# Token table of the expert slots by one-hot products in place of a scatter through memory

### What is the reference?

```python
grp = top_k(softmax(x @ router_group_w + b), 1)         # 1 of 4 groups
p_in, idx_in = top_k(softmax(logits within grp), 2)     # 2 of its 8 experts
expert = grp * 8 + idx_in                               # 640 x 2 pairs, 32 experts
order = argsort(expert)
padded = (counts + 31) // 32 * 32                       # whole blocks of 32 per expert
dest = (cumsum(padded) - padded)[expert] + rank         # the slot of each pair
buf_tok[dest] = token                                   # slot -> token
blk_e = expert of each block of 32 slots
yb = (silu(xb @ wg[e]) * (xb @ wu[e])) @ wd[e]          # xb = x[buf_tok], block by block
out[buf_tok] += yb * gate
```

### What was edited?

The token table is made on the chip. The slot of each pair is split into its block (slot shifted right by 5) and its row in it (the low 5 bits). For each of the ten columns of pairs VectorE builds a one-hot row of the block (76 wide) and one of the row (32 wide), the latter times the token number; ten accumulated products of 128 pairs each give the table of 32 rows x 76 blocks, which is copied to `tok_i`. The scatter, the zeroed table in memory, and the read back are gone. Ranks: the tiles before each tile are summed as they come (`before`), so that ranks and counts are two products of width 192 instead of 40 of width 32. The experts of the first 8 blocks are computed ahead of those of the other 68, which TensorE waits for only at the end of each turn of the loop.

```diff
 # TensorE
-for t in range(NT):
-    for q in range(t + 1):
-        m = matmul(ps[0][:, NE * t:NE * (t + 1)], mask if q == t else ones, ohs[:, q, :], start=q == 0, stop=q == t)
-for q in range(NT):
-    m = matmul(ps[0][:, NE * NT:NE * (NT + 1)], ones, ohs[:, q, :], start=q == 0, stop=q == NT - 1)
-m.then_inc(*S.tick("rank"))
-pe.wait_ge(*s_route.dve.at("eb"))
+matmul(ranks, mask, ohf, start=True, stop=False)
+matmul(ranks, ones, bef, start=False, stop=True).then_inc(*S.tick("rank"))
+pe.wait_ge(*s_route.dve.at("places"))
+for c in range(2 * NT):
+    m = matmul(ps[1][0:BT, 0:NB], in_row[:, c, :], in_block[:, c, :], start=c == 0, stop=c == 2 * NT - 1)
+m.then_inc(*S.tick("table"))
+pe.wait_ge(*s_route.dve.at("eb0"))
...
 # TensorE, end of each turn of the loop over pairs of blocks
+    pe.wait_ge(*s_route.dve.at("eb"))
...
 # GpSimd
-nc.gpsimd.memset(zi, 0); nc.gpsimd.iota(tid, ...)
-pool.wait_ge(tz_out, 16)
-pool.wait_ge(*s_route.dve.at("slots"))
-for t in range(NT):
-    for k in range(2):
-        indirect_dma_start(out=tokd, out_offset=slot_i[:, t, k:k + 1], in_=tid[:, t:t + 1]).then_inc(tok_out, 16)
-pool.wait_ge(tok_in, 16)
 pool.wait_ge(h2_out, 16 * NT)
-pool.wait_ge(*s_route.dve.at("pend"))
+pool.wait_ge(*s_route.dve.at("tok"))
...
 # ScalarE
-act.wait_ge(tok_out, 16 * 2 * NT)
-act.dma_start(tok_i, tokd.rearrange("(b s) o -> s (b o)", s=BT)).then_inc(tok_in, 16)
...
 # VectorE, in each router tile
+then(tensor_tensor(before[:, it + 1, :], before[:, it, :], ohs[:, it, :], ALU.add))
...
 # VectorE, after the slots
+then(tensor_scalar(block_i, slots, 5, None, ALU.arith_shift_right))
+then(tensor_scalar(row_i, slots, BT - 1, None, ALU.bitwise_and))
+then(tensor_copy(block_f, block_i))
+then(tensor_copy(row_f, row_i))
+then(tensor_tensor(in_block, block_iota, b3(block_f, NB), ALU.is_equal))
+then(tensor_tensor(in_row, row_iota, b3(row_f, BT), ALU.is_equal))
+then(tensor_tensor(by_token, by_token, b3(token, 2 * BT), ALU.mult), "places")
 then(tensor_copy(pend_i, pend), "pend")
-then(tensor_tensor(big_block, pend, b3(block_iota, NE), ALU.is_le))
-then(tensor_reduce(ebf, big_block, AX.X, ALU.add))
-then(tensor_copy(eb_i, ebf), "eb")
+FIRST = 8
+for b0, b1 in ((0, FIRST), (FIRST, NB)):
+    then(tensor_tensor(big_block[:, b0:b1, :], pend, b3(block_iota[b0:b1], NE), ALU.is_le))
+    then(tensor_reduce(ebf[:, b0:b1], big_block[:, b0:b1, :], AX.X, ALU.add))
+    then(tensor_copy(eb_i[:, b0:b1], ebf[:, b0:b1]), "eb" if b0 else "eb0")
+    if b0 == 0:
+        dve.wait_ge(*s_route.pe.at("table"))
+        then(tensor_copy(tok_i, ps[1][0:BT, 0:NB]), "tok")
```

More of the change, by code:

```diff
@@ L47 @@
 BIG = 1e30
-T_ID, T_SEL, T_SUM, T_ONE, T_BLK, T_MASK, T_LVL, T_EYE, T_HEAD, T_IOTA, T_BIOTA, T_THR, T_EXP, T_END = (
-    0, 128, 384, 388, 516, 644, 1668, 2436, 2500, 2502, 2506, 2506 + NB, 2506 + NB + THRS, 2506 + NB + THRS + NE)
+T_ID, T_SEL, T_SUM, T_ONE, T_BLK, T_MASK, T_LVL, T_EYE, T_HEAD, T_IOTA, T_BIOTA, T_THR, T_EXP, T_TOK, T_END = (
+    0, 128, 384, 388, 516, 644, 1668, 2436, 2500, 2502, 2506, 2506 + NB, 2506 + NB + THRS, 2506 + NB + THRS + NE, 2506 + NB + THRS + NE + NT)
 KQ = 4
@@ L84, in shape_tables @@
     t[:, T_EXP:T_EXP + NE] = np.arange(NE)
+    t[:, T_TOK:T_TOK + NT] = j + P * np.arange(NT)
     return t
@@ L216, in program @@
         oh = scr[:, 0, 0:2 * NT * NE].rearrange("p (k t e) -> p k t e", k=2, t=NT)
[L217 to L222, removed]
+        ohs = scr[:, 1, 0:(NT + 1) * NE].rearrange("p (t e) -> p t e", e=NE)
+        before = scr[:, 1, (NT + 1) * NE:2 * (NT + 1) * NE].rearrange("p (t e) -> p t e", e=NE)
+        gates = scr[:, 1, 384:394].rearrange("p (t k) -> p t k", k=2)
+        slot_f = scr[:, 1, 400:410].rearrange("p (t k) -> p t k", k=2)
+        cnt, nblk, pend, base = scr[:, 1, 416:448], scr[:, 1, 448:480], scr[:, 1, 480:512], scr[:, 1, 512:544]
+        block_f, row_f = scr[:, 1, 544:554], scr[:, 1, 560:570]
+        gi = sb("gi", [P, 2 * NT + NT + NB + NE + NB + 2 + 8 + 20], I32)
         zeros = scr[:, 2, 0:256]
-        slot_i, tid = gi[:, 0:10].rearrange("p (t k) -> p t k", k=2), gi[:, 10:15]
+        slot_i = gi[:, 0:10].rearrange("p (t k) -> p t k", k=2)
+        block_i, row_i = gi[:, 25 + 2 * NB + NE:35 + 2 * NB + NE], gi[:, 35 + 2 * NB + NE:45 + 2 * NB + NE]
         eb_i, pend_i, tok_i = gi[:, 15:15 + NB], gi[:, 15 + NB:15 + NB + NE], gi[0:BT, 15 + NB + NE:15 + 2 * NB + NE]
         idx_u, mi8 = gi[0:BT, 15 + 2 * NB + NE:17 + 2 * NB + NE], gi[:, 17 + 2 * NB + NE:25 + 2 * NB + NE]
-        zi = cw[0:NB, :, :].rearrange("p a b -> p (a b)").bitcast(I32)
         fmf, modf = flat(fm[:, :, :]), modk[:, :, :, :].rearrange("p c b n -> p (c b n)")
@@ L239, in program @@
         big_count, big_block = modf[:, 0:NE * THRS].rearrange("p (e m) -> p e m", m=THRS), modf[:, 4 * D:4 * D + NB * NE].rearrange("p (b e) -> p b e", e=NE)
-        ebf = modf[:, D:D + NB]
+        ebf, slotm = modf[:, D:D + NB], modf[:, 2 * D + 512:2 * D + 512 + NT * NE].rearrange("p (t e) -> p t e", e=NE)
+        in_block = modf[:, D + 128:D + 128 + 2 * NT * NB].rearrange("p (c b) -> p c b", b=NB)
+        in_row = modf[:, 2 * D:2 * D + 2 * NT * BT].rearrange("p (c s) -> p c s", s=BT)
         h2d = nc.dram_tensor("h2_rows", (TOK, D), F32).ap()
-        tokd = nc.dram_tensor("slot_token", (NB * BT, 1), I32).ap()
         yd = nc.dram_tensor("expert_rows", (NB * BT, D), F32).ap()
@@ L267, in program @@
         norm2_in, router_in = sem("norm2_in"), sem("router_in")
-        wout_in, cst_in, h2_out, tz_out, tok_out, tok_in = (sem(n) for n in ("wout_in", "cst_in", "h2_out", "tz_out", "tok_out", "tok_in"))
+        wout_in, cst_in, h2_out = (sem(n) for n in ("wout_in", "cst_in", "h2_out"))
         fin_in = sem("fin_in")
@@ L421, in _ @@
             sp.dma_start(x[:, 1:, :], A["x_sample"][0].rearrange("(t p) d -> p t d", p=P)).then_inc(x_again, 16)
-            sp.wait_ge(*s_route.pool.at("zi"))
-            sp.dma_start(tokd.rearrange("(b s) o -> b (s o)", b=NB), zi[:, 0:BT]).then_inc(tz_out, 16)
             w_dram = [A[n].rearrange("l e (p k) n -> p (l e) (k n)", p=P) for n in ("expert_gate", "expert_up")]
@@ L1033, in _ @@
             pe.wait_ge(*s_tail.dve.at("last", NT - 1))
-            for t in range(NT):
-                for q in range(t + 1):
-                    m = nc.tensor.matmul(ps[0][:, NE * t:NE * (t + 1)], tab[:, T_MASK + 2 * P:T_MASK + 3 * P] if q == t else ones, ohs[:, q, :], start=q == 0, stop=q == t)
-            for q in range(NT):
-                m = nc.tensor.matmul(ps[0][:, NE * NT:NE * (NT + 1)], ones, ohs[:, q, :], start=q == 0, stop=q == NT - 1)
-            m.then_inc(*S.tick("rank"))
-            pe.wait_ge(*s_route.dve.at("eb"))
+            ranks, ohf, bef = ps[0][:, 0:NE * (NT + 1)], ohs.rearrange("p t e -> p (t e)"), before.rearrange("p t e -> p (t e)")
+            nc.tensor.matmul(ranks, tab[:, T_MASK + 2 * P:T_MASK + 3 * P], ohf, start=True, stop=False)
+            nc.tensor.matmul(ranks, ones, bef, start=False, stop=True).then_inc(*S.tick("rank"))
+            pe.wait_ge(*s_route.dve.at("places"))
+            for c in range(2 * NT):
+                m = nc.tensor.matmul(ps[1][0:BT, 0:NB], in_row[:, c, :], in_block[:, c, :], start=c == 0, stop=c == 2 * NT - 1)
+            m.then_inc(*S.tick("table"))
+            pe.wait_ge(*s_route.dve.at("eb0"))
             def rows_pe(p, k0, k1):
@@ L1215, in _ @@
                 slot_pool(it)
[L1216 to L1219, removed]
-            pool.wait_ge(tz_out, 16)
-            pool.wait_ge(*S.so_far())
-            pool.wait_ge(*s_route.dve.at("slots"))
-            for t in range(NT):
-                for k in range(2):
-                    nc.gpsimd.indirect_dma_start(out=tokd, out_offset=bass.IndirectOffsetOnAxis(ap=slot_i[:, t, k:k + 1], axis=0),
-                                                 in_=tid[:, t:t + 1], in_offset=None).then_inc(tok_out, 16)
-            pool.wait_ge(tok_in, 16)
             pool.wait_ge(h2_out, 16 * NT)
-            pool.wait_ge(*s_route.dve.at("pend"))
+            pool.wait_ge(*s_route.dve.at("tok"))
             n_blocks = pool.value_load(pend_i[0:1, NE - 1:NE], min_val=1, max_val=2 * PAIRS - 1)
@@ L2065, in _ @@
             b3 = lambda ap, n: ap.unsqueeze(2).to_broadcast([P, ap.shape[-1], n])
-            ohd, ohsd, gad = scr[:, 0, :], scr[:, 1, 0:NT * NE], scr[:, 1, 2 * NT * NE:2 * NT * NE + 2 * NT]
+            ohd, ohsd, gad = scr[:, 0, :], scr[:, 1, 0:NT * NE], scr[:, 1, 384:394]
             dve.sem_inc(*s_mix.dve.open())
@@ L2156, in tail_dve @@
                 then(nc.vector.tensor_tensor(ohsd[:, bass.ds(it * NE, NE)], ohd[:, bass.ds(it * NE, NE)], ohd[:, bass.ds(it * NE + NT * NE, NE)], ALU.add))
+                then(nc.vector.tensor_tensor(before[:, it + 1, :], before[:, it, :], ohs[:, it, :], ALU.add))
                 dve.wait_ge(*s_tail.act.at("e2", it))
@@ L2164, in _ @@
             mix_dve(0)
+            nc.vector.memset(ohs[:, NT, :], 0.0).then_inc(*s_route.dve.tick())
```

(23 more changed lines are left out.)

### What did one profiled run look like?

One profiled execution on the slowest core, in us unless ns is written; L12 is line 12 of the kernel. 1 busy time (PEld: TensorE's weight loads), 2 busy tenths in 40 slices (PEclk: granted clock), 3 DMA queues, 4 the chain that ended last, 5 costly groups with the idle time before them and its releaser, 6 DMA issues.

```text
span 1899.9 us, 47999 instructions
## 1 busy us (share of the span) xinstructions
PE 1464.2 (77%) x19752; PEld 1085.1 (57%) x19753; DVE 742.3 (39%) x1820; ACT 600.1 (32%) x1439; POOL 242.7 (13%) x425
## 2 busy tenths in 40 slices
PE   4989999969998489889996567626878767667880
PEld 2655566458877377777775334325656645445660
DVE  3000160136654477677775455221222212111226
ACT  3000124745554455555553121201212202111223
POOL 1000000021110432223220000021111101000112
PEclk9999998979999799999998678758989978777995
DMA  9433407000000000000001201525896999999984
GB/s 354 113 116 132 147 2 266 33 12 24 2 2 2 6 2 2 2 11 3 2 21 66 102 12 35 203 72 182 342 406 245 359 409 401 408 408 402 397 319 171
DMA packets 90006, 294.10 MB, mean 155 GB/s; under 512 B 23351, under 2 KB 36407, under 8 KB 81562
## 3 DMA queue, kind: packets, MB, share of 16 engines
q1 hardware_dynamic: 80350, 272.56, 37.7%
q0 software_dynamic: 4496, 12.72, 2.0%
q10 hardware_dynamic: 5040, 7.09, 1.1%
HBM read 269.28 MB, written 23.08 MB: 154 GB/s over the span
## 4 chain that ended last, share of the span: by engine, by line
PE 32%; DMA 15%; DVE 10%; issue 4%; ACT 2%; POOL 1%; DVEq 0%; SPq 0%; POOLq 0%; ACTq 0%
PE ps L1061 8%; DMA ring<-in_expert_up 7%; PE ps L1012 4%; PE ps L1073 4%; DMA fm<-in_expert_up 4%; PE ps L603 3%; PE ps L612 2%; PE ps L818 2%; PE ps L1044 2%; DMA hT<-in_expert_down 2%; PE ps L856 1%; DMA x<-in_x_sample 1%; DVE ring L1806 1%; PE ps L1021 1%; PE ps L866 1%
## 5 line engine op out<-in xcount | busy, mean ns | idle before, releaser
L527 PE MATMUL ps<-hT,ring 128*128 128x320 f32 x704 | 197.6, 441 | 8.4 <-ACT hT L1284 5.5
L527 PEld LDWEIGHTS ps<-hT,ring 128*128 128x128 f32 x704 | 135.6, 194 | 76.0 <-issue 18.7
L1371 ACT COPY ring<-ps 64x256 f32<-64x256 f32 x300 | 109.9, 366 | 191.3 <-PE ps L603 187.6
L1651 ACT ACT_TABLE_LOAD x54 | 69.3, 1283 | 293.4 <-DVE vz L2219 293.3
L1061 PE MATMUL ps<-fm,vz 128*32 128x128 f32 x3456 | 121.2, 305 | 52.4 <-DMA fm<-in_expert_gate 19.1
L1061 PE MATMUL ps<-ring,vz 128*32 128x128 f32 x3456 | 116.2, 298 | 57.2 <-issue 28.0
L2219 DVE COPY vz<-ps 32x256 f32<-32x256 f32 x216 | 90.3, 418 | 149.2 <-PE ps L1073 144.2
L1061 PEld LDWEIGHTS ps<-fm,vz 128*32 128x32 f32 x3456 | 108.3, 123 | 70.4 <-issue 23.7
L1061 PEld LDWEIGHTS ps<-ring,vz 128*32 128x32 f32 x3456 | 105.4, 121 | 74.3 <-issue 37.8
L1806 DVE COPY_PREDICATED ring<-tab,ps 128x256 f32<-128x256 int32 x150 | 66.8, 446 | 172.4 <-PE ps L612 172.4
L2211 DVE TENSOR_TENSOR vz<-vz,ps 128x128 f32<-128x128 f32 x54 | 15.6, 288 | 278.1 <-PE ps L1061 230.7
(11 more groups left out here) (363 smaller groups left out, 2417.3 us busy)
## 6 DMA issues: line engine op xcount, KB each, us to landing
fm<-in_expert_gate SPq DMA_DIRECT2D x16, 2048.0 KB, 17.2
fm<-in_expert_up SPq DMA_DIRECT2D x16, 2048.0 KB, 21.8
hT<-in_expert_down SPq DMA_DIRECT2D x16, 2048.0 KB, 23.5
ring<-in_expert_gate SPq DMA_DIRECT2D x16, 2048.0 KB, 17.0
ring<-in_expert_up SPq DMA_DIRECT2D x16, 2048.0 KB, 21.1
fm<-in_expert_down SPq DMA_DIRECT2D x16, 2048.0 KB, 23.6
x<-in_ada_w SPq DMA_DIRECT2D x8, 2048.0 KB, 11.1
ring<-in_w_in SPq DMA_DIRECT2D x7, 2048.0 KB, 8.2
```

Of the source, the lines that this page charges most:

```text
L527: m = nc.tensor.matmul(ps[2 * (job % 2) + g][:, 0:HALF], ring[:, u, k, P * ct:P * (ct + 1)], hT[:, k, HALF * g:HALF * (g + 1)], start=k == ...
L1371: then(nc.scalar.copy(r_y[rows, :, rows], ps[0][rows, 0:256].rearrange("p (s n) -> p s n", n=RD)), f"y{k}_{it}")
L1651: nc.scalar.activation(e_h[p], ps[2 + p][:, 0:P], ACT.Silu).then_inc(*S.tick("silu"))
```

### What were the times without the change?

| What | Before |
|---|---|
| time, median of 3 runs (lowest to highest) | 1899.16 us (1898.29 to 1902.42) |
| the profiled execution: its time, its span | 1901.8 us, 1899.9 us |
| TensorE busy | 1464.2 us (77%) |
| VectorE / ScalarE / GpSimd busy | 742.3 / 600.1 / 242.7 us |
| moved by DMA | 294.10 MB, mean 155 GB/s |
| chain that ended last, by engine | PE 32%, DMA 15%, DVE 10%, issue 4%, ACT 2%, POOL 1% |

### What was predicted before the run?

The path from last router tile to first gathered rows, then the weight stream released by the first blocks, sets the end. Savings of 7.4 and 17.7 us, minus 1, net 24: 1899 - 24 = 1875 us, range 1870 to 1881.

### Did it help?

Run time went down by 1.0%.

The changed kernel takes 1880.3 us (median of 4 runs, 1876.82 to 1886.11) against 1900.53 us of the kernel before beside it: ratio 0.9896, 95% interval 0.9877 to 0.9915. That is 20.2 us less; 1875 was forecast, with 1870 to 1881 as the range.

What follows compares the result with a forecast made beforehand.

Steps and rivals of the forecast that it cites:

- two savings: Between last router tile and first gathered rows: ranks save 7.4 us, slots to rows saves 17.7 us.
- a path along which nothing else runs: From last router tile through ranks and slots to first gathered rows: nothing else runs, so the net 24 us all counts.
- Ranks in two products: TensorE's 40 rank products, 1242.96 to 1251.70 us, become two 192-wide ones taking 1.3 us: saving 7.4 us.
- The stream follows the first block: Expert 2 and later weight loads start when first blocks free their home, so the whole stream moves with the first block.
- Slots to rows: From slots done to gathered rows arriving: 28.0 us becomes 10.3, a saving of 17.7 us.
- 5.5 us in all: Making the token table on chip: VectorE operations, ten table products at 0.22 us (2.2), copy and hand-overs.
- The 4.8 us after that stay: After the old read back ends at 1279.56 us, the stretch until rows arrive at 1284.37 stays unchanged.
- beside the gather: Experts of blocks after the first eight are computed while rows are gathered; no cost was put in the sum.
- the fetch of the loop's code: Strongest counter-case: TensorE uses its present wait to fetch loop code, so the first block starts as now; 1901 us.
- The router tiles: The running sum adds a 0.2 us operation to each of five router tiles: minus 1 us.

### Why was the prediction right, and which terms were off?

The forecast was 24 us less, 1875, from two savings on a path along which nothing else runs; 20.2 us were measured. Both savings and the path are there in the trace. But 1880.3 lies only 0.7 us inside the upper end of the range of 1870 to 1881, and two of the four runs lie above it: one saving was too large by 2.2 us, and 2.0 us were lost where the sum had nothing.

**The main cause: the round trip of the token table through memory is gone.** With ten scatters, their landing and the read back it was 28.0 us from the slots to the first gathered rows; with the one-hot table it is 12.5. With the scatter put back alone, the rest of the change kept, the kernel was 0.9977 of the kernel before (0.9961 to 0.9993) where the whole change is 0.9896 (0.9877 to 0.9915): that is 0.0081 of 1900 us, 15.4 us of the 20. In the trace of that kernel TensorE's first work on the rows, counted from the start of the ranks, comes 14.9 us later than in the changed one, and the third block 17.0 later: the first block itself was 0.6 quicker there, and 2.7 are the price of a shorter code ahead of the loop (see below) and not of the round trip.

**Ranks in two products: right, 7.4 us forecast, 7.1 measured.** From the first product to the copy of the counts it is 1.76 us instead of 8.84. The two 192-wide products start at 1243.52 and end at 1245.17, 1.65 us where 1.3 was taken, between a price per instruction (0.4) and one per column (2.6). That the estimate came so near is in part luck: it set two products of the code against 40 records of the trace, and each product shows as two records. Counted alike, it is 20 products that became two, and the bounds are 0.9 us (four records at 0.22) and 5.2 us (768 columns in place of 1280 that took 8.74). With only the ranks changed the kernel was 0.9975 of the time before (0.9954 to 0.9995), 4.7 us; in its trace the first work on the rows comes 7.1 us earlier, and the third block only 3.3. Where the other 4 went is told under the first blocks of the loop.

**The stream follows the first block: right.** The claim was that all weight loads from expert 2 on are released by blocks and not tied to a time. The first load of expert 2 is issued 20.3 us earlier. From the third block to the last, the changed kernel is ahead by 19.0 to 21.9 us, and by 20.0 at the last; in 200 us of the weight stream (from 1500 us before, from 1480 us after) the DMA share is 1.01 in both.

**Slots to rows: the term mis-sized, 17.7 us forecast, 15.5 measured.** "5.5 us in all" for making the table was 6.0; the ten products took 2.74 us, not 2.2. Here too ten products were priced as ten records of 0.22 us; they are twenty, 4.4 us at that price, and what saved the estimate is that each took 0.14 (their weight loads, 32 columns wide in place of 128, took 0.12 us against 0.22). "The 4.8 us after that stay", the stretch from the finished table to the landed rows, was the larger miss: from the copy of the table to the rows it is 6.5 us. GpSimd's first index copy took 1.55 us instead of 0.18, because VectorE was comparing 2176 elements per partition at that moment (the split of the experts puts this operation there) and the copy ended only when the comparison did, at 1258.37 and 1258.32 us. With that comparison put behind the gather, the copy took 0.18 us and the rows came 1.35 us sooner. The prediction had called that comparison harmless, "beside the gather". The Trainium skill, SBUF — State Buffer, section "SBUF: two separate sides", says that VectorE and GpSimd share a port pair as an exclusive lock, which a VectorE operation with two SBUF inputs holds against a GpSimd operation that reads SBUF, the memory on the chip that both work on; the trace agrees: 1.55 and 1.36 us for copies that began inside a two-input comparison, 0.19 for one that began inside a one-input reduction.

**The first blocks of the loop: a term that was not in the sum, minus 2.0 us.** From TensorE's first work on the gathered rows to the third block (counted to the transpose of its hidden rows, `hT`) it is 37.79 us instead of 35.76: 0.8 more up to the first block, 0.9 from there to the second, 0.4 from there to the third. The first block's 128 gate products took 6.09 us at a mean granted clock of 0.59, against 5.12 at 0.71 before: TensorE came out of its wait at half its clock (granted clock 0.50, 1.2 of 2.4 GHz) in both, and the clock rose later in this execution. In two other kernels with the same TensorE code it took 9.4 and 9.5 us to the first block's `hT`, as the 9.6 before, so nothing shows that these 0.8 us belong to the change. From the first block to the second it took 0.9 us more, and that goes with the code: 9.9 to 10.4 us in the three kernels that share this TensorE code, 9.4 in the kernel before, 12.9 and 13.2 with the scatter back or the ranks alone. The 0.4 to the third block stay unexplained; this step takes 16.8 to 17.3 us over all the kernels. When TensorE's code ahead of the loop was brought back to the old length, once with products that nobody reads and once with counters, the 13.2 became 9.4 and 9.1, and with the products the kernel was 0.9958 of the time before (0.9937 to 0.9979) instead of 0.9975. So the 4 us that the ranks alone lost by the third block lay in where the loop's code starts (the two intervals of time overlap; it is the traces that show it). The prediction named the fetch of the loop's code, but as a loss of the time in which to fetch it; the time was not what mattered, since the same wait of 32.7 us ahead of the first rows went with 9.4 in the kernel before and with 13.2 with the ranks alone, and a wait of 19.7 us, with the unread products, with 9.4.

**The router tiles: minus 1 us forecast, not told apart from chance.** The ranks start 0.56 us later than before in the profiled pair, but as that start varies by 9 us between profiles, the figure shows nothing. The operation itself takes 0.19 us in the last router tile.

The sum of the two traces, with 0.6 for the later start of the ranks: 7.1 + 15.5 - 0.6 - 2.0 = 20.0, where the spans differ by 20.1.

What stays open: which property of the code's place decides (only the length ahead of the loop was changed), and that it is the fetch of instructions that TensorE waits for: the profile shows a wait for nothing that it records.

### What carries over to other kernels?

A table of a few thousand numbers that is scattered to memory and read back on the way to the first gather costs a chain of issues and landings (23 us here); one-hot rows and ten small products made it in 6 us, and as the weight stream is released by its first consumers, nearly all of the saving reached the end. When work is moved off the path to run "beside" something, look at what it runs beside: a long two-input VectorE operation held a 0.18 us GpSimd copy for 1.4 us. And when code ahead of a loop gets shorter or longer, read the first blocks of the loop again in the trace: the second moved by up to 4 us with nothing but the instruction count. When a price is taken from a trace, count the new work in the same unit: here a product of the code is two records.

### What did the runs show of the hardware?

The first entry into the code of block 1, the second block of the loop (block 0 is the first), depends on how many TensorE instructions stand ahead of the loop. The wait of TensorE ahead of block 1's gate products was 0.84 us (then a second one of 0.49 to 0.75 us after 28 products) at the old count, in three kernels; 2.58 us in the changed kernel (32 instructions fewer: weight loads and products) and 2.02 and 2.19 us (the latter with a second one of 0.40) in two kernels with the same TensorE code; and 3.89 and 4.15 us with 72 fewer instructions. The longest waits cost twice: after 4.15 us the granted clock was 0.68 over the next products, which took 5.37 us, while after 0.84 us it stayed at 1.00 and the same products took 4.1 without the second wait. After 2.58 us it also stayed at 1.00 (3.99 us). The table of stretches of the kernel with the ranks alone (columns as in the section on the result):

```profile
1293.80:1299.20 5.40, 5.32 (x129) 5.13 (x129) 0.00 (x0) 0.32 (x2) 0.00 (x0) 0.68 0.22 47
```

and of the kernel with the ranks alone and as many instructions as before, by products that nobody reads:

```profile
1289.30:1294.10 4.80, 4.03 (x128) 3.57 (x128) 1.17 (x3) 1.56 (x2) 0.00 (x0) 1.00 0.37 74
```

The Trainium skill, Runtime: NRT & Kernel Launch, section "Instruction fetch mechanics", says that instructions are fetched in blocks ahead of use and in sequence, and that a taken branch out of what is held stops the engine for a fetch. That a branch of the loop waits on its first entry, by an amount that goes with the place of the code, agrees with it; the runs don't show the blocks themselves.

A scatter is held in the same way as the copy. In the kernel before, the first of the ten took 3.13 us while the other nine took 0.95 to 0.97, and the two-input comparison of 2.69 us ran from 1256.66 to 1259.35 beside it:

```profile
1256.66 2.69 DVE L2195 TENSOR_TENSOR modk<-scr,tab 128x2432 f32<-128x2432 f32 x1
1257.32 3.13 POOL L1225 DMA_INDIRECT slot_token<-gi  x1 [262.33 <-DVE gi L2194]
```

That it was the first is not the reason: in the changed kernel with the scatter put back, the first took 1.23 us after 253 us of rest, and the second, which began inside the long comparison, took 2.19:

```profile
1244.07 2.43 DVE L2203 TENSOR_TENSOR modk<-scr,tab 128x2176 f32<-128x2176 f32 x1
1245.14 2.19 POOL L1228 DMA_INDIRECT slot_token<-gi  x1 [0.30 <-issue]
```
